# A home of its own for the first weight unit behind two block boundaries, and a new order of work at the boundaries

## The edit

Units 22 and 55, the first ones of the dense part and of mixer 1, go to tok_hi and tok_lo instead of slot 1. Such a unit looks back five units, which covers the last reader of those buffers, and the next user of slot 1 (unit 25, or 58) looks back six. In the end of mixer 0 both engines round unit 22 right behind unit 21; before, ScalarE did it behind the first squares and VectorE behind the first half of the boundary. Unit 25 or 58 is rounded inside the boundary instead of at the start of the next stage. In the boundary ScalarE's second half of squares goes behind the rounding of unit first + 2, and VectorE multiplies quarter 1 by the gain ahead of the low part of unit first + 1 instead of behind that of first + 2. On TensorE, the transpose of quarter 1 moves from behind the last unit of token tile 0 into its middle, and that of quarter 3 comes one block earlier. No arithmetic is added or removed.

```diff
--- before.py
+++ after.py
@@ -267,6 +267,20 @@
         POS = (0, 2, 1, 3)
         TOKEN_ORDER = (0, 2, 1, 3)
 
+        ASIDE = (DENSE_AT, MIX_AT[1])
+
+        def home(like):
+
+            if like in ASIDE:
+                return tok_hi[:, :], tok_lo[:, :]
+            return w_hi[:, like % SPLIT, :], w_lo[:, like % SPLIT, :]
+
+        def look_back(like):
+
+            if like in ASIDE:
+                return 5
+            return 2 * SPLIT if like - SPLIT in ASIDE else SPLIT
+
         def quarter(tensor, q):
             return tensor[:, q % 2, (q // 2) * CW:(q // 2 + 1) * CW]
 
@@ -363,8 +377,8 @@
                 like = u if like is None else like
                 act.wait_ge(unit_landed[like % RAW], turns * 16 + 16 * (like // RAW + 1))
                 if not isinstance(u, int) or u >= SPLIT:
-                    act.wait_ge(unit_used, u - SPLIT + 1)
-                nc.scalar.activation(w_hi[:, like % SPLIT, :], raw[:, like % RAW, :], ACT.Copy).then_inc(hi_ready, 1)
+                    act.wait_ge(unit_used, u - look_back(like) + 1)
+                nc.scalar.activation(home(like)[0], raw[:, like % RAW, :], ACT.Copy).then_inc(hi_ready, 1)
 
             def square(source, n, i, q):
 
@@ -424,7 +438,8 @@
                 at = MIX_AT[l]
                 z = Z[l]
                 for c in range(7):
-                    hi(at + 2 * c + 3)
+                    if l == 0 or c:
+                        hi(at + 2 * c + 3)
                     if c == 0:
                         act.wait_ge(rstd_ok, 2 * l + 1)
 
@@ -460,10 +475,13 @@
                         hi(at + 20)
                     evict_hT(3 * l + 1, 4 - z, q, q)
                 hi(at + 21)
+                if l == 0:
+                    hi(at + 22)
                 square_out(2 * l, z, 0)
                 square_out(2 * l, z, 2)
                 root_out(2 * l, 0)
-                hi(at + 22)
+                if l:
+                    hi(at + 22)
 
             def dense():
 
@@ -478,8 +496,9 @@
                         nc.scalar.activation(gT_hi[:, 1 - par, :, :],
                                              bank[2 + 1 - par][:, :].rearrange("p (f s) -> p f s", f=2),
                                              ACT.Copy).then_inc(gT_h, 1)
-                    hi(DENSE_AT + (s + 3), DENSE_AT + sl + 3, turns)
-                    if like == 0:
+                    if like:
+                        hi(DENSE_AT + (s + 3), DENSE_AT + sl + 3, turns)
+                    else:
                         act.wait_ge(rstd_ok, 2)
 
                     act.wait_ge(unit_used, DENSE_AT + (s + 2))
@@ -626,10 +645,11 @@
                 evict_hT(k + 2, 0, 0, 0)
                 if k == 0:
                     hi(first + 1)
+                evict_hT(k + 2, 0, 1, 2)
+                hi(first + 2)
                 square_out(k, base, 3)
                 root_out(k, 1)
-                evict_hT(k + 2, 0, 1, 2)
-                hi(first + 2)
+                hi(first + 3)
                 square_of_x(2 * k + 2, 0)
                 evict_hT(k + 2, 0, 2, 1)
                 evict_hT(k + 2, 0, 3, 3)
@@ -704,8 +724,8 @@
 
                 like = u if like is None else like
                 dve.wait_ge(hi_ready, u + 1)
-                nc.vector.tensor_tensor(w_lo[:, like % SPLIT, :], raw[:, like % RAW, :],
-                                        w_hi[:, like % SPLIT, :].bitcast(F32), ALU.subtract).then_inc(lo_ready, 1)
+                high, low = home(like)
+                nc.vector.tensor_tensor(low, raw[:, like % RAW, :], high.bitcast(F32), ALU.subtract).then_inc(lo_ready, 1)
 
             def rsqrt(dst, v, part, half, exponent=0, width=NT):
 
@@ -797,13 +817,11 @@
             def boundary(k, base, first):
 
                 tile_0(k, base)
-                if k == 0:
-                    lo(first)
                 evict_hT(k + 2, 0, 0, 0)
+                times_post(k, base, 1)
                 lo(first + 1)
                 evict_hT(k + 2, 0, 1, 2)
                 lo(first + 2)
-                times_post(k, base, 1)
                 rms_out(k, 1)
                 new_x(k, 1)
                 new_xn(k, 1)
@@ -812,6 +830,7 @@
                 evict_hT(k + 2, 0, 2, 1)
                 new_xn(k, 3)
                 evict_hT(k + 2, 0, 3, 3)
+                lo(first + 3)
                 rms(2 * k + 2, rstd[:, 0, :])
                 nc.vector.tensor_copy(st[:, 4, :], rstd[:, 0, :]).then_inc(rstd_ok, 1)
 
@@ -832,7 +851,8 @@
                             nc.vector.tensor_copy(seqU[:, g, :].rearrange("p (i m a) -> p a i m", i=2, a=2),
                                                   bank[side + g][:, :].rearrange("p (a i m) -> p a i m", a=2, i=2))\
                                 .then_inc(fa_out, 1)
-                    lo(at + 2 * c + 3)
+                    if l == 0 or c:
+                        lo(at + 2 * c + 3)
                     if c == 1:
                         spatial_weights(l)
                         dve.wait_ge(z_out, 14 * l + 2)
@@ -911,6 +931,8 @@
                 evict_hT(3 * l + 1, side, 2, 2)
                 evict_hT(3 * l + 1, side, 3, 3)
                 lo(at + 21)
+                if l == 0:
+                    lo(at + 22)
 
             def rest(q, par):
                 dve.wait_ge(gT_h, q)
@@ -925,7 +947,8 @@
                         lo(DENSE_AT + (s + 2), DENSE_AT + sl + 2)
                     if like >= 1:
                         rest(g, 1 - par)
-                    lo(DENSE_AT + (s + 3), DENSE_AT + sl + 3)
+                    if like:
+                        lo(DENSE_AT + (s + 3), DENSE_AT + sl + 3)
                     dve.wait_ge(silu_ok, (g + 1) * NT)
                     for t in range(NT):
                         nc.vector.scalar_tensor_tensor(hid[:, par, t, :], bank[up_bank(like, t)][:, GW:2 * GW],
@@ -1226,15 +1249,17 @@
                         elif third:
                             pe.wait_ge(post_ok, 4 * k + 2 * t + 1)
                         if (t, j) == (1, 0):
-                            part_up(dst[t], u, u, 0, t, (0, 1))
+                            part_up(dst[t], u, u, 0, t, (0,))
                             next_hT(k, 3)
-                            last = part_up(dst[t], u, u, 0, t, (2, 3))
+                            last = part_up(dst[t], u, u, 0, t, (1, 2, 3))
+                        elif (t, j) == (0, 2):
+                            part_up(dst[2], u + 2, u + 2, 0, t, (0, 1))
+                            next_hT(k, 1)
+                            last = part_up(dst[2], u + 2, u + 2, 0, t, (2, 3))
                         else:
                             last = part_up(dst[2 * (j // 2) + t], u + j, u + j, j % 2, t)
                         if t:
                             last.then_inc(unit_used, 1)
-                        if (t, j) == (0, 2):
-                            next_hT(k, 1)
 
             def route_T(q):
 
@@ -1249,7 +1274,8 @@
 
             def weights(slot, k):
                 cols = slice(k * CW, (k + 1) * CW)
-                return w_hi[:, slot % SPLIT, cols], w_lo[:, slot % SPLIT, cols]
+                high, low = home(slot)
+                return high[:, cols], low[:, cols]
 
             def mixer(l):
                 at = MIX_AT[l]
```

## What the kernel has to compute

```python
for l in range(DEPTH):                       # DEPTH = 2
    h = rms_norm(x, pre_mix_g[l])
    y = token_mixer(h, w_in[l], w_fourier[l], w_gmlp[l], w_out[l], ...)
    x = x + rms_norm(y, post_mix_g[l])       # boundary: mixer -> channel part
    h = rms_norm(x, pre_ffn_g[l])
    if l % 2 == 0:
        y = swiglu(h, ffn_w1[i], ffn_w3[i], ffn_w2[i])          # "dense part", width 2816
    else:
        y = moe_swiglu(h, router_w[i], router_b[i], moe_w1[i], moe_w3[i], moe_w2[i])
    x = x + rms_norm(y, post_ffn_g[l])       # boundary: dense part -> second mixer

def rms_norm(x, g):
    return x * rsqrt(mean(x * x, axis=-1) + 1e-6) * g
def swiglu(h, w1, w3, w2):
    return (silu(h @ w1) * (h @ w3)) @ w2
```

## Where the time went without the edit

| | |
|---|---|
| median of 3 runs | 1479.39 us (1477.84 to 1481.66) |
| profiled execution | 1479.08 us, span 1477.3 us |
| mean granted TensorE clock | 0.994 |
| PE (matmul) busy | 1452.9 us, 98% |
| VectorE busy | 1155.9 us, 78% |
| ScalarE busy | 965.4 us, 65% |
| PE busy, 147 to 161 us (first boundary) | 12.52 of 14.00 us |
| PE busy, 161 to 171 us (start of the dense part) | 8.61 of 10.00 us |
| PE busy, 335 to 350 us (second boundary) | 13.40 of 15.00 us |
| PE busy, 350 to 362 us (start of mixer 1) | 11.85 of 12.00 us |

### One profiled run, no edit

The page is one execution under the profiler, slowest core; times in us unless marked ns, Lnnn a source line. Parts: engine busy times, 40 slices in busy tenths (PEclk is TensorE's granted clock), DMA queues, the critical chain, the costliest instruction groups (busy, mean ns, idle before and its releaser), DMA issues.

```text
span 1477.3 us, 18462 instructions
## 1 busy us (share of the span) xinstructions
PE 1452.9 (98%) x6628; PEld 1201.6 (81%) x6628; DVE 1155.9 (78%) x888; ACT 965.4 (65%) x768; POOL 8.8 (1%) x20
## 2 busy tenths in 40 slices
PE   8999999999999999999999999999999999999997
PEld 7888788887888888888888888888888888887885
DVE  5647655457657888988988888898898898887887
ACT  5444544446355677777777777777777777776775
POOL 1000000000000000000000000000000000000000
PEclk9999999999999999999999999999999999999999
DMA  9644655555445399999999999999999999998993
GB/s 380 223 171 142 226 179 193 183 187 199 155 171 181 139 368 368 371 372 375 362 356 363 372 368 359 374 372 355 369 368 370 360 377 353 368 370 327 351 366 128
DMA packets 62334, 442.04 MB, mean 299 GB/s; under 512 B 7040, under 2 KB 7040, under 8 KB 9424
## 3 DMA queue, kind: packets, MB, share of 16 engines
q1 hardware_dynamic: 60624, 435.87, 78.7%
q0 software_dynamic: 1664, 5.55, 1.1%
HBM read 440.35 MB, written 1.05 MB: 299 GB/s over the span
## 4 chain that ended last, share of the span: by engine, by line
PE 94%; DVE 2%; ACT 2%; issue 1%; DMA 1%; SPq 0%; DVEq 0%; ACTq 0%
PE bank L1193 30%; PE bank L1195 29%; PE bank L1194 29%; PE bank L1491 2%; DVE w_lo L707 1%; DMA x_res<-x 1%; ACT w_hi L367 1%; PE bank L1201 0%; PE bank L1300 0%; PE bank L1289 0%; PE bank L1527 0%; PE bank L1529 0%; PE bank L1391 0%; ACT hT_hi L378 0%; PE bank L1309 0%
## 5 line engine op out<-in xcount | busy, mean ns | idle before, releaser
L707 DVE TENSOR_TENSOR w_lo<-raw,w_hi 128x2048 fp32r<-128x2048 f32 x413 | 940.1, 2289 | 240.2 <-ACT w_hi L367 239.1
L367 ACT ACTIVATE w_hi<-raw 128x2048 fp32r<-128x2048 f32 x413 | 790.3, 1916 | 215.3 <-PE bank L1195 210.7
L1193 PE MATMUL bank<-w_hi,hT_hi 128*128 128x512 f32 x1360 | 539.9, 397 | 7.5 <-DVE w_lo L707 3.4
L1195 PE MATMUL bank<-w_hi,hT_lo 128*128 128x512 f32 x1360 | 531.5, 391 | 0.0
L1194 PE MATMUL bank<-w_lo,hT_hi 128*128 128x512 f32 x1360 | 530.7, 390 | 0.0
L1193 PEld LDWEIGHTS bank<-w_hi,hT_hi 128*128 128x128 f32 x1360 | 256.1, 188 | 62.3 <-issue 4.6
L1195 PEld LDWEIGHTS bank<-w_hi,hT_lo 128*128 128x128 f32 x1360 | 255.8, 188 | 54.5
L1194 PEld LDWEIGHTS bank<-w_lo,hT_hi 128*128 128x128 f32 x1360 | 256.4, 189 | 50.9
L1193 PE MATMUL bank<-w_hi,gT_hi 128*128 128x512 f32 x536 | 210.0, 392 | 0.0
L1195 PE MATMUL bank<-w_hi,gT_lo 128*128 128x512 f32 x536 | 208.8, 390 | 0.0
L1194 PE MATMUL bank<-w_lo,gT_hi 128*128 128x512 f32 x536 | 208.6, 389 | 0.0
(11 more groups left out here) (164 smaller groups left out, 586.0 us busy)
## 6 DMA issues: line engine op xcount, KB each, us to landing
raw<-units_b SPq DMA_DIRECT2D x336, 1024.0 KB, 7.1
raw<-units_a SPq DMA_DIRECT2D x77, 1024.0 KB, 4.8
gain_post<-gains POOLq DMA_DIRECT2D x4, 512.0 KB, 4.1
gain_pre<-gains POOLq DMA_DIRECT2D x3, 512.0 KB, 4.9
x_res<-x SPq DMA_DIRECT2D x2, 512.0 KB, 8.9
gain_pre<-ln_gb POOLq DMA_DIRECT2D x2, 512.0 KB, 6.7
out<-x_res SPq DMA_DIRECT2D x4, 256.0 KB, 2.6
ws<-w_spatial POOLq DMA_DIRECT2D x2, 256.0 KB, 7.6
```

Of the source, the lines that this page charges most:

```text
L367: nc.scalar.activation(w_hi[:, like % SPLIT, :], raw[:, like % RAW, :], ACT.Copy).then_inc(hi_ready, 1)
L707: nc.vector.tensor_tensor(w_lo[:, like % SPLIT, :], raw[:, like % RAW, :], w_hi[:, like % SPLIT, :].bitcast(F32), ALU.subtract).then_inc(l ...
L1193: nc.tensor.matmul(dst, xh, wh, start=start, stop=False)
L1195: return nc.tensor.matmul(dst, xl, wh, start=False, stop=stop)
```

## On the chip

About level: a run takes 0.33% less time than it did.

The kernel took 1473.57 us (median of 15 runs, 1472.46 to 1477.57) against 1478.44 us for the kernel before (15 runs, 1476.66 to 1482.18): 4.87 us less, a ratio of 0.9967 with a 95% interval of 0.9959 to 0.9975.

What follows compares the result with a forecast made beforehand. TensorE, busy for 98% of the span, was taken to bound the kernel. 2.6 us at the first boundary and net 0.2 at the second, about 2.8 off 1479.4, gave 1476.7 us, between 1474.2 and 1479.6.

Steps and rivals of the forecast that it cites:

- the change can only close gaps at the boundaries: Whole kernel: no matmul is added or removed, so only TensorE's gaps at the two boundaries can close.
- the two named waits: First boundary: TensorE waits 1.41 us for hT_lo and 1.37 us for the product behind silu.
- the wait for hT_lo hangs on the normalised quarter 1: First boundary: VectorE reaches quarter 1 only at 155.88, behind unit 24's low part; the change brings it about 1.2 us sooner.
- 1.0 us for the first boundary: First boundary, hT_lo wait: 1.0 us won, with quarter 1 1.2 us sooner and TensorE standing some 0.4 us before its transpose.
- the first boundary would win 2.6 us: First boundary: 1.0 us from the hT_lo wait, 0.2 from a small gap, 1.37 from the second wait.
- the 0.2 for the small gap: First boundary: 0.2 us won for a small gap ahead of unit 24.
- the 1.37 for the second wait: First boundary: unit 25's low part, 2.29 us of VectorE, leaves the chain from rstd to the product; 1.37 us go whole.
- all four gaps closed: Both boundaries: the gaps of 1.48, 1.39, 1.60 and 0.15 us bound the gain at 4.6 us.
- the second boundary would win a net 0.2 us: Second boundary: the 1.41 us wait shrinks, but about 0.7 us is given back by the gain product's new place; net 0.2.
- unit 58, mixer 1's fourth, was not waited for: Second boundary: TensorE did not wait for unit 58 before, so no gain was counted for it.
- unit 22's rounding moves into idle time: End of mixer 0: unit 22's work moves into idle time there; no separate gain was stated.
- The strongest way to the other side: Both boundaries: VectorE's reordered queue delays splits, new mid-unit waits of 2 us each, time near 1481; slower had chance 0.03.

## Afterwards

### Why the prediction missed

**The main cause.** The change took 4.87 us off, because TensorE stands still for much less time at the two block boundaries. Two stretches with the same matmuls show it: 22.11 us became 18.75 at the first boundary and 22.95 became 21.59 at the second, 4.72 us together. With the new boundary orders alone, and no unit in the branch buffers, the stretches were 20.31 and 21.61 us, 3.14 us less than before. With the homes (units 22 and 55 in the branch buffers) and the early rounding alone they were 20.53 and 22.57 us, 1.96 us less. The two overlap by 0.38 us, a gap at the second boundary that either of them closes. So the orders carry about two thirds, and the homes on top of them 1.58 us, nearly all at the first boundary, mainly by what they allow there: rounding the dense part's fourth unit (25) before rstd is known instead of between rstd and the first hidden product. With that one rounding put back, the first stretch was 19.98 us.

**Where the forecast of 1476.7 us was off.** It was 3.13 us too high. 0.95 us of this is no matter of the mechanism: the kernel before had a median of 1479.39 us in the three runs that the forecast started from and of 1478.44 in 15. With the lower figure the range would have begun at 1473.25 us and held the measured 1473.57. The rest is the gain: 1.16 us too little at the second boundary, 0.76 too little at the first, 0.15 us outside the two stretches, and 0.1 us because 1479.4 less 2.8 is 1476.6 and not 1476.7.

**That the change can only close gaps at the boundaries, and that the two named waits go: right.** The waits of 1.41 and 1.37 us at the first boundary are gone, and what follows the second boundary is 4.67 us earlier up to the routing stage.

**That the wait for hT_lo hangs on the normalised quarter 1: wrong as it stands, and this step failed at both boundaries.** The quarter came 1.32 us sooner in the change (1.2 forecast), and TensorE stood before its transpose, in the middle of the unit, for 0.28 us (0.4 forecast). But the run with the transposes back in their old place, and all else as in the change, had the quarter just as early, and the whole wait of 1.41 us was there again at both boundaries; the kernel took 1476.64 us against 1479.07. The wait hung on what comes behind the transposes: the ScalarE copy and the VectorE split, 2.01 us from the start of the transposes to the next matmul (156.74 to 158.75), in which TensorE had nothing else to run. In the change the same way takes 2.07 us (155.30 to 157.37), and six matmuls, 1.4 us, of the unit's second half run in it. The matmul that waited follows its predecessor by 0.42 us, where 0.23 is usual. The earlier quarter counts only together with the new place: with the new place and the old vector orders TensorE stood before the transposes for 1.09 us instead. The forecast priced this move by when quarter 1 is ready and hardly by what TensorE runs meanwhile. That its 1.0 us for the first boundary came near all the same was partly luck.

**That the first boundary would win 2.6 us: mis-sized, it was 3.36.** Wrong was also the price of a wait. I took the idle time in brackets, 1.41 and 1.37 us. By the starts of the rows the breaks cost more. TensorE's rows of the kernel before; the waits of 1.41 and 1.37 us stand ahead of the rows at 158.75 and 169.37:

```profile
147.67 0.60 PE L1201 MATMUL bank<-cst,mix 128*128 128x128 f32 x4
148.02 0.48 PE L1193 MATMUL bank<-w_hi,hT_hi 128*128 128x512 f32 x1
...
156.74 0.60 PE L1201 MATMUL bank<-cst,mix 128*128 128x128 f32 x4
...
167.61 0.39 PE L1195 MATMUL bank<-w_hi,hT_lo 128*128 128x512 f32 x1
...
358.78 0.60 PE L1280 MATMUL bank<-cst,ws 128*128 128x128 f32 x4
359.52 0.50 PE L1193 MATMUL bank<-w_hi,hT_hi 128*128 128x512 f32 x1
```

From the four transposes to the next matmul are 0.35 us in a running stream (147.67 to 148.02) and 2.01 us where the 1.41 stands (156.74 to 158.75), so that wait cost 1.65 us; the one ahead of the hidden transpose cost 1.53 us (1.76 from start to start, 167.61 to 169.37, where 0.23 is usual). The bracket counts from the written end of the row ahead. A matmul is written with 0.39 us while the next one starts 0.23 us behind it, and four transposes with 0.60 us where the next row starts after 0.35: 0.16 and 0.25 us of a break are hidden in that. The Trainium skill, "Perfetto Trace Analysis", section "Tensor Engine Instruction (MATMUL, LD_WEIGHTS)", says that the end of a TensorE row is computed from the instruction's size and not observed. The trace fits that: rows are 0.39 us long at a distance of 0.23. Three small breaks carry no bracket on TensorE's rows at all: 0.23 us at 153.88, 0.19 at 162.26 and 0.05 at 169.78. All five add up to 3.65 us before, against 0.52 after (0.28, 0.05 and 0.19). By terms: the 1.0 for the first wait came to 1.32, the 0.2 for the small gap to 0.23 and the 1.37 for the second wait to 1.58, 3.13 in all. The last 0.2 of the 3.36 us are pace: behind a break or a group of transposes one matmul starts 0.31 to 0.34 us ahead of the next, the following ones stand 0.230 to 0.232 us apart for some microseconds, and in the long run it is 0.227.

**That even with all four gaps closed the gain would be 4.6 us, and so stay near or within 0.3%: the bound was wrong for the same reason.** The 4.62 us were idle time by written ends. The change won 4.72 us in the stretches and still left breaks there, by the starts of the rows 0.52 us at the first boundary and 0.88 at the second, besides one break at the second that both kernels have alike. The measured gain is 0.33%, with an interval of 0.25 to 0.41%, so the runs do not decide on which side of 0.3% it lies.

**That the second boundary would win a net 0.2 us: wrong, it was 1.36.** The forecast had the wait of 1.41 us only shrink, and 0.7 us given back ahead of unit 56, the second one of mixer 1. The second half was nearly right: the split of quarter 2 came later, and its break cost 0.55 us (0.78 from start to start). But the wait went whole, though the normalised quarter 1 was only 0.38 us sooner here: there too the six matmuls stand in the way that it had filled with idle time. By the starts of the rows the sum is 1.65 us for this wait and 0.38 for the gap ahead of unit 58, less 0.55 for the split of quarter 2 and 0.14 around the new place of the transposes: 1.34.

**That unit 58, mixer 1's fourth, was not waited for: wrong.** In the kernel before the matmul at 359.52 started 0.74 us behind the transposes' start, where 0.36 is usual: 0.38 us without a bracket, and VectorE had ended that unit's low part at 359.47. With homes and early rounding alone the second stretch fell by exactly this, 22.95 to 22.57 us. It is no extra on top of the orders, which alone reached 21.61.

**That unit 22's rounding moves into idle time: right, and by itself it wins nothing.** With homes and old orders the way from the transpose of quarter 2 to the first matmul of token tile 1 took 11.08 us, as before. Together with the new orders it does win something: without the homes unit 22's low part delayed the split of quarter 2, TensorE waited 0.26 us for it, and the first stretch was 20.31 us, against 19.98 with homes but late rounding of unit 25.

**The strongest way to the other side,** new waits of 2 us each in the middle of a unit, came nowhere near: before the transposes they were 0.28 and 0.09 us, and the delayed split of quarter 2 cost 0.55 us at the second boundary. Only with the vector engines left in their old order did TensorE stand before the transposes for 1.09 and 0.91 us by the brackets, and even that kernel was 3.03 us faster than before.

### What to carry to other kernels

Price a bubble of a saturated TensorE by the distance of starts, against the same distance where nothing waits, and not by the idle time in brackets: here the brackets missed 0.16 to 0.24 us of each long break and the whole of breaks up to 0.38 us. A transpose whose result must come back through two other engines belongs ahead of work that does not need it, and its input must be early enough for that place: on top of the homes, the new place alone won 1.00 us in the two stretches, the earlier input alone won nothing (it cost 0.19, one profile each), and both together won 2.76. A spare buffer pays where it takes work off a chain: the rehomed unit itself won nothing alone, the next user of its old slot did.

### What the runs showed of the hardware, not expected

TensorE's granted clock falls in the routing stage in all seven profiled runs, and not always at the same place: the first fall lies between 474 and 483 us. In the profiled run of the change the granted clock was at half, 1.2 GHz, from 474 us on, in that of before only from about 483 us (windows; the number ahead of the DMA share is the granted clock). Of the kernel after:

```profile
468.00:474.00 6.00, 5.32 (x37) 4.76 (x36) 4.24 (x9) 5.12 (x11) 0.53 (x1) 1.00 0.57 203
474.00:478.00 4.00, 4.00 (x21) 3.67 (x19) 2.33 (x9) 3.86 (x7) 0.00 (x0) 0.52 0.29 96
...
486.00:490.00 4.00, 4.00 (x20) 3.60 (x20) 3.86 (x8) 0.00 (x0) 0.00 (x0) 0.78 0.00 0
```

Of the kernel before:

```profile
478.00:482.00 4.00, 3.65 (x32) 3.40 (x31) 2.91 (x10) 3.20 (x8) 0.00 (x0) 1.00 0.44 139
482.00:486.00 4.00, 4.00 (x19) 3.52 (x18) 3.61 (x14) 4.00 (x4) 0.00 (x0) 0.61 0.00 0
```

Ahead of the fall TensorE ran the logits' 128x8 matmuls, with gaps: in the run of the change it was busy for 5.32 of the 6 us from 468 on. That run's lead over the run of before shrank across this stage, from 4.67 us (a ScalarE row at 459.12 instead of 463.79) to 1.86 us (another at 491.01 instead of 492.87), and its span of 1475.1 us shows only 2.2 us of gain. The windows differ there in the granted clock, so I put the 2.8 us down to the longer time at 1.2 GHz; no run tests it alone. The profiled run with the new orders alone fits that: its clock fell only near 481 us, and its span was 1472.7 us, shorter than the profiled one of the full change, though its two stretches are 1.58 us longer. The runs of the change with a mean clock of 0.995 took about 1472.5 to 1473.4 us, the one of 1477.57 had 0.992. So the scatter of both kernels, some 5 us, is as large as the change's effect, and a single profile's span would have misjudged it; why one run falls early and another late stays open.
